# Delta rule: the old state enters the update through an identity product on TensorE, and VectorE scales the sum from PSUM

**Trace summary.** The page is one execution under the profiler, slowest core; times in us unless marked ns, Lnnn a source line. Parts: engine busy times, 40 slices in busy tenths (PEclk is TensorE's granted clock), DMA queues, the critical chain, the costliest instruction groups (busy, mean ns, idle before and its releaser), DMA issues. The chain is left out here.

```text
span 1112.7 us, 33787 instructions; the slowest of 8 cores (1096.4 to 1112.7 us)
## 1 busy us (share of the span) xinstructions
PE 992.8 (89%) x14354; PEld 950.4 (85%) x14354; DVE 775.3 (70%) x1544; ACT 537.9 (48%) x1122; POOL 376.9 (34%) x524
## 2 busy tenths in 40 slices
PE   5799799999999828698889888889988999999996
PEld 5799799999998727587888888889878999999995
DVE  5657884965354883587988978887755688886453
ACT  5342252224553324575767767656544444444452
POOL 0000679950395510433434434343340132330000
PEclk9899899999998969699999999988886899999998
DMA  7833564273453270113130101210007356556621
GB/s 198 233 96 80 126 189 140 64 181 116 138 119 95 74 167 17 38 44 100 35 88 25 46 26 27 69 36 20 4 12 219 106 187 185 180 174 191 189 88 40
DMA packets 124966, 115.84 MB, mean 104 GB/s; under 512 B 30464, under 2 KB 111488, under 8 KB 124800
## 3 DMA queue, kind: packets, MB, share of 16 engines
q1 hardware_dynamic: 124816, 113.68, 36.4%
HBM read 95.77 MB, written 16.71 MB: 101 GB/s over the span
## 5 line engine op out<-in xcount | busy, mean ns | idle before, releaser
L1015 PE MATMUL in_pp<-in_x_hi,in_w_hi 128*128 128x416 f32 (+1 forms) x352 | 132.7, 377 | 31.1 <-DVE in_w_lo L815 31.1
L1016 PE MATMUL in_pp<-in_x_lo,in_w_hi 128*128 128x416 f32 (+1 forms) x352 | 126.1, 358 | 0.0
L1017 PE MATMUL in_pp<-in_x_hi,in_w_lo 128*128 128x416 f32 (+1 forms) x352 | 126.0, 358 | 0.0
L2190 PE MATMUL rw_ring<-rw_XD,rw_Dpt 64*64 64x128 f32 (+1 forms) x1584 | 96.4, 261 | 15.6 <-DVE rw_Dpt L1900 15.1
L1015 PEld LDWEIGHTS in_pp<-in_x_hi,in_w_hi 128*128 128x128 f32 x352 | 69.1, 196 | 35.9 <-DVE in_w_lo L815 22.8
L742 ACT ACTIVATE home_zo<-in_zrow,in_rest 128x416 f32<-128x416 f32 (+1 forms) x50 | 31.8, 636 | 135.9 <-issue 82.5
L2190 PEld LDWEIGHTS rw_ring<-rw_XD,rw_Dpt 64*64 64x64 f32 x1584 | 77.9, 137 | 21.5 <-DVE rw_Dpt L1900 18.5
L815 DVE TENSOR_TENSOR in_w_lo<-home_raw,in_w_hi 128x1024 fp32r<-128x1024 f32 x38 | 56.5, 1487 | 53.6 <-ACT in_w_hi L709 53.2
L1376 PE MATMUL tail_bank<-tail_xn_hi,tail_w_hi 128*128 128x264 f32 (+1 forms) x272 | 79.5, 292 | 0.0
L1376 PE MATMUL tail_bank<-tail_xn_lo,tail_w_hi 128*128 128x264 f32 (+1 forms) x272 | 78.2, 287 | 0.0
L1376 PE MATMUL tail_bank<-tail_xn_hi,tail_w_lo 128*128 128x264 f32 (+1 forms) x272 | 78.1, 287 | 0.0
(11 more groups left out here) (443 smaller groups left out, 3291.3 us busy)
## 6 DMA issues: line engine op xcount, KB each, us to landing
home_raw<-in_w_in SPq DMA_DIRECT2D x38, 512.0 KB, 4.6
early_raw<-in_w_gate SPq DMA_DIRECT2D x15, 512.0 KB, 4.2
early_raw<-in_w_val SPq DMA_DIRECT2D x15, 512.0 KB, 3.7
scratch_zr<-home_zo SPq DMA_DIRECT2D x36, 208.0 KB, 2.4
home_raw<-in_w_down SPq DMA_DIRECT2D x8, 512.0 KB, 3.6
early_raw<-in_w_down SPq DMA_DIRECT2D x8, 512.0 KB, 3.8
home_raw<-scratch_zr SPq DMA_DIRECT2D x7, 576.0 KB, 5.2
home_raw<-in_w_gate SPq DMA_DIRECT2D x7, 512.0 KB, 4.3
```

The lines of the kernel that those rows point to most:

```text
L1015: pe.matmul(out, wh[:, k, :], of_slot(xh, x, k), start=(k == 0), stop=False)
L1016: pe.matmul(out, wh[:, k, :], of_slot(xl, x, k), start=False, stop=False)
L1017: mm = pe.matmul(out, wl[:, k, :], of_slot(xh, x, k), start=False, stop=(k == KD - 1))
L2190: last = pe.matmul(out[HALF[1 - i] if crossed else h, j, :], l[h, j], by, start=alone or (opens and n == 0 and j == 0), stop=alone or (clo ...
```

**Timings so far.**

| what | value |
|---|---|
| median of 3 runs | 1108.65 us (1105.51 to 1115.49) |
| profiled execution, its own time | 1114.46 us |
| span of its slowest core (core 2) | 1112.7 us |
| TensorE matmul busy | 992.8 us, 89% |
| VectorE busy | 775.3 us, 70% |
| ScalarE busy | 537.9 us, 48% |
| GpSimd busy | 376.9 us, 34% |
| mean granted TensorE clock, core 2 | 0.938 |
| window 470 to 831 us: TensorE, VectorE busy | 324.51, 293.01 of 361 us, clock 0.95 |

**Computes.**

```python
def _rwkv7(z, s0, w0, w2, a0, a2, g2, k_k, k_a, r_k, lnx_g, lnx_b):
    ...
    def step(S, inp):
        r_t, w_t, k_t, v_t, kk_t, a_t = inp
        sa = jnp.einsum('bhvk,bhk->bhv', S, -kk_t)
        S = (S * w_t[:, :, None, :] + sa[..., None] * (kk_t * a_t)[:, :, None, :]
             + v_t[..., None] * k_t[:, :, None, :])
        return S, jnp.einsum('bhvk,bhk->bhv', S, r_t)

    tm = lambda t: jnp.moveaxis(t, 1, 0)
    s_last, y = lax.scan(step, s0, (tm(r4), tm(w4), tm(k4), tm(v4), tm(kk), tm(a4)))
    ...
```

**Patch.** A new step Sv multiplies the old state by the identity mask and opens the accumulation in the PSUM bank; S, whose products are the same as before, then closes it. Sv is placed alone in TensorE's order: of chunk b at the start of the round, of chunk a directly before S. The bank is taken from the ring when Sv is sent. S waits for the end of Sv, since it writes into the same bank. The VectorE step Sadd is gone; S on VectorE takes the place of Sadd in the order and multiplies the sum in PSUM by the decay. It now also waits for the decays, and until the readers RH, Yv and Sv of the chunk before have read the buffer that it overwrites.

```diff
-PE_TURN = ("AqbT.b-|D2.b-|S.b-- ss X4.a-|Vt.b- ...
+PE_TURN = ("Sv.b-- AqbT.b-|D2.b-|S.b-- ss X4.a-|Vt.b- ...
-           "... Y.a- g S.a-|X32.b-|RHv.b- D2.a w+ a+ Z64.b-|RH.b- ...
+           "... Y.a- g Sv.a- S.a-|X32.b-|RHv.b- D2.a w+ a+ Z64.b-|RH.b- ...
-DVE_TURN = ("... Dt.a+ D.a+ O.a+ Sadd.a X32.b S.a Dt2.a+ ...
+DVE_TURN = ("... Dt.a+ D.a+ O.a+ S.a X32.b Dt2.a+ ...
-           "sg++ Dt8.a+ AqbT.b+ Dt2.b+ Sadd.b AqkT.b+ X4.a+ nmax++ inv++ S.b Xt.a+ ...
+           "sg++ Dt8.a+ AqbT.b+ Dt2.b+ S.b AqkT.b+ X4.a+ nmax++ inv++ Xt.a+ ...
-OPENING = {"RHv": "RH", "Yv": "Y"}
+OPENING = {"RHv": "RH", "Yv": "Y", "Sv": "S"}
-... "S": ("dve", "Sadd")}
+... "S": ("dve", "S")}
-                    elif name == "Sadd":
+                    elif name == "S":
                         after("pe", "S", t, q)
-                        for reader in ("RH", "Yv"):
+                        after("act", "decays", t)
+                        for reader in ("RH", "Yv", "Sv"):
                             after("pe", reader, *chunk_before(t, q))
-                        dve.tensor_tensor(S[1 - q][:], result(t, q, "S"), state_in(t, q)[:], ALU.add).then_inc(dve_out[q], 1)
-                    elif name == "S":
-                        after("dve", "Sadd", t, q)
-                        after("act", "decays", t)
-                        new = S[1 - q]
-                        dve.tensor_tensor(new[:], new[:], pc[t % 2][:, :, q:q + 1].to_broadcast([P, HP, C]), ALU.mult).then_inc(dve_out[q], 1)
+                        dve.tensor_tensor(S[1 - q][:], result(t, q, "S"), pc[t % 2][:, :, q:q + 1].to_broadcast([P, HP, C]), ALU.mult).then_inc(dve_out[q], 1)
-                                by = masks[h, ID] if r is None else r[h, j]
+                                of, by = [masks[h, ID] if x is None else x[h, j] for x in (l, r)]
...
-                        after("pe", {"RH": "RHv", "Y": "Yv"}[name], t, q)
+                        after("pe", {"RH": "RHv", "Y": "Yv", "S": "Sv"}[name], t, q)
+                    elif name == "Sv":
+                        if is_samples(t):
+                            until(smp_in, 16)
+                        else:
+                            after("dve", "S", *chunk_before(t, q))
+                        terms = [(None, state_in(t, q))]
```

More of the change, by code:

```diff
@@ L1441 @@
 HALF = [slice(0, HD), slice(HD, P)]
-PE_TURN = ("AqbT.b-|D2.b-|S.b-- ss X4.a-|Vt.b- AqkT.b-|D4.b- squares-- AqbT.a-|Z32.a- RHv.a- kinv X32.a-|RH.a- D8.b-|AqkT.a- bonus Z64.a- spread-- "
-           "X64t.a- X4.b-|Yv.a-|AakT.b- U.a- Z32.b-|AabT.a|Vt.a Y.a- g S.a-|X32.b-|RHv.b- D2.a w+ a+ Z64.b-|RH.b- D4.a|AakT.a X64t.b- Yv.b-|AabT.b U.b- "
+PE_TURN = ("Sv.b-- AqbT.b-|D2.b-|S.b-- ss X4.a-|Vt.b- AqkT.b-|D4.b- squares-- AqbT.a-|Z32.a- RHv.a- kinv X32.a-|RH.a- D8.b-|AqkT.a- bonus Z64.a- spread-- "
+           "X64t.a- X4.b-|Yv.a-|AakT.b- U.a- Z32.b-|AabT.a|Vt.a Y.a- g Sv.a- S.a-|X32.b-|RHv.b- D2.a w+ a+ Z64.b-|RH.b- D4.a|AakT.a X64t.b- Yv.b-|AabT.b U.b- "
            "D8.a|Y.b- centred- ")
-DVE_TURN = ("y_bonus- y_gate- bonus+ Dt.a+ D.a+ O.a+ Sadd.a X32.b S.a Dt2.a+ Xt32.b hat_b.b+ AakT.a+ X64t.b X2.a+ Dt4.a+ Dt.b+ D.b+ O.b+ ld++ L++ X3.a+ "
-           "sg++ Dt8.a+ AqbT.b+ Dt2.b+ Sadd.b AqkT.b+ X4.a+ nmax++ inv++ S.b Xt.a+ X2.b+ Dt4.b+ AqbT.a+ kkn++ X32.a+ y_inv b++ Xt32.a+ Dt8.b+ X3.b+ "
+DVE_TURN = ("y_bonus- y_gate- bonus+ Dt.a+ D.a+ O.a+ S.a X32.b Dt2.a+ Xt32.b hat_b.b+ AakT.a+ X64t.b X2.a+ Dt4.a+ Dt.b+ D.b+ O.b+ ld++ L++ X3.a+ "
+           "sg++ Dt8.a+ AqbT.b+ Dt2.b+ S.b AqkT.b+ X4.a+ nmax++ inv++ Xt.a+ X2.b+ Dt4.b+ AqbT.a+ kkn++ X32.a+ y_inv b++ Xt32.a+ Dt8.b+ X3.b+ "
            "hat_b.a++ AqkT.a+ X64t.a+ X4.b+ y_scale AakT.b+ Xt.b+ ")
@@ L1460 @@
 NBANK = 6
-LAST_READ = {"AabT": ("act", "Bt"), "AakT": ("act", "Kt"), "D4": ("dve", "X2"), "D8": ("dve", "X3"), "S": ("dve", "Sadd")}
+LAST_READ = {"AabT": ("act", "Bt"), "AakT": ("act", "Kt"), "D4": ("dve", "X2"), "D8": ("dve", "X3"), "S": ("dve", "S")}
 LAST_READ |= {n: ("act", n) for n in ("D2", "Z32", "Z64", "Vt", "RH", "U", "Y")} | {n: ("dve", n) for n in ("AqbT", "AqkT", "X4", "X32", "X64t")}
@@ L2188, in product @@
                             for i, h in enumerate(HALF):
-                                by = masks[h, ID] if r is None else r[h, j]
-                                last = pe.matmul(out[HALF[1 - i] if crossed else h, j, :], l[h, j], by, start=alone or (opens and n == 0 and j == 0),
+                                of, by = [masks[h, ID] if x is None else x[h, j] for x in (l, r)]
+                                last = pe.matmul(out[HALF[1 - i] if crossed else h, j, :], of, by, start=alone or (opens and n == 0 and j == 0),
                                                  stop=alone or (closes and n == len(terms) - 1 and j == HP - 1))
```

**Outcome.** Run time went up by 0.91%.

| kernel | median us | runs | ratio to the kernel before, 95% interval |
|---|---|---|---|
| before | 1105.59 | 1103.35 to 1128.68, 18 runs | |
| changed | 1116.36 | 1112.69 to 1178.9, 18 runs | 1.0091 (1.0076 to 1.0105) |

The change makes the kernel slower by 0.9%, some 10 us. The highest times are runs in which one die had a lower clock, which the ratio leaves out.

What follows compares the result with a forecast made beforehand. Neither engine bounds a whole round: VectorE paces about 568 to 582 us, elsewhere it waits for TensorE. +0.75 +0.1 -0.5 -0.1 = +0.25 us over 17 rounds, about +4 us, perhaps 1 more; predicted 1112 us, range 1098 to 1121.

Steps and rivals of the forecast that it cites:

- Chunk a costs about 0.75 us a round: TensorE in chunk a: unpaired identity product about 0.47 us, state product's wait for its end 0.3 us; about +0.75 us a round.
- Chunk b's product falls where TensorE waits for VectorE: TensorE in chunk b: the added identity product lands in a wait for VectorE, perhaps +0.1 us a round.
- VectorE sets the pace in chunk b's part: VectorE in chunk b: one pass removed and the scaling pass shorter, worth about 0.5 us a round.
- 0.1 us more elsewhere: Other relief in VectorE's queue, -0.1 us a round.
- The rounds with outputs add 1 us in all: Last rounds, where outputs Yv and Y are added and TensorE is busier: may add 1 us more.
- The stage after is untouched: The stage after 831 us, behind the delta-rule stage: no change.
- The rival in which the time falls to 1088 us: Waits absorb TensorE's 0.75 us, VectorE's relief saves 1.2 us a round, 21 us; faster by over 1% had chance 0.15.

**Why the prediction was right in range and direction, and where it was wrong.**

The prediction said 1112 us, 3 us over the 1108.65 us then known, within a range of 1098 to 1121. Measured were 1116.36 us against 1105.59 us: inside the range, but a loss of 10 us where 3 were forecast. The sum itself, 17 rounds of 0.25 us and up to 1 us for the last ones, comes to 1113 to 1114 us. That the time came as near as 4 us is partly luck: the forecast started from 1108.65 us, 3 us above the median of the 18 runs, while it missed the loss by 7 us. The main cause of the measured outcome is the identity product on TensorE, that of chunk a above all: put into the old kernel alone, with both VectorE passes kept, it takes the time to 1115.74 us, ratio 1.0095; without it the changed kernel is at 0.9976; with the change in chunk a alone the ratio is 1.0080, in chunk b alone 1.0008. In the following, a round is one turn of the engines' order, two chunks; the figures of a round are means of five rounds that only update the state, on 8 cores.

- **Chunk a costs about 0.75 us a round (0.47 for a product without partner, 0.3 for the wait of the state product for its end).** Right. The distance between VectorE's last step ahead of the state pass and the state pass grew from 0.76 to 1.42 us. In the trace the product's matmuls start over 0.46 us, and the state product 0.29 us after the last of them (medians). No run separated the two by its time: sending the product three products earlier removed the wait for its end but gave a later product a wait of 0.51 us for a PSUM bank. That the lack of a partner counts is in line with the Trainium skill, TensorEngine Tiling (Array Packing), Key Properties: different tiles of the array can run in parallel. The trace agrees: without a partner a product of 8 matmuls took 0.47 us (575.27 to 575.74); and where chunk a's product joined a group ahead, two of the rounds went from 20.0 to 19.3 us, though the whole kernel gained only 2 to 4 us by it.
- **Chunk b's product falls where TensorE waits for VectorE and costs perhaps 0.1 us.** Right as to the place, for the rounds that only update the state: TensorE's wait for VectorE's transpose there was, in one round each,

```profile
614.06 0.27 PE L2190 MATMUL rw_ring<-rw_XD,rw_Dpt 64*64 64x64 f32 x1 [1.14 <-DVE rw_Dpt L1900]
```

```profile
617.76 0.27 PE L2186 MATMUL rw_ring<-rw_XD,rw_Dpt 64*64 64x64 f32 x1 [0.52 <-DVE rw_Dpt L1900]
```

in the kernel before and in the changed one (1.11 and 0.51 us on average). The 0.1 us itself is below what the runs can tell: with the change in chunk b alone a round took 20.02 us against 19.78, of which 0.21 us were more breaks on TensorE that no semaphore explains.

- **VectorE sets the pace in chunk b's part, so its relief there is worth 0.5 us a round, and 0.1 us more elsewhere.** Wrong, and the step that failed: the relief brought nothing in these rounds. VectorE was busy without a gap there, but that was no proof that its work set the pace. The scaling pass stood between the reciprocal and the step that uses it, kkn, which also needs a product of TensorE in between. VectorE before:

```profile
615.39 0.95 DVE L1852 RECIPROCAL rw_n<-rw_n 128x128 f32<-128x128 f32 x1
616.26 0.63 DVE L1933 TENSOR_TENSOR rw_S<-rw_S,rw_pc 128x256 f32<-128x256 f32 x1
616.81 0.43 DVE L1904 STREAM_TRANSPOSE rw_Xt<-rw_XD 128x256 f32<-128x256 f32 x1
...
617.83 0.64 DVE L1861 TENSOR_TENSOR rw_p_kkn<-home_raw,rw_side 128x512 f32<-128x512 f32 x1
```

TensorE's answer to the reciprocal, before:

```profile
616.40 1.09 PE L2140 MATMUL rw_side<-rw_n,home_zo 64*64 64x128 f32 x16
```

VectorE in the changed kernel:

```profile
619.18 0.95 DVE L1852 RECIPROCAL rw_n<-rw_n 128x128 f32<-128x128 f32 x1
620.05 0.39 DVE L1904 STREAM_TRANSPOSE rw_Xt<-rw_XD 128x256 f32<-128x256 f32 x1
...
621.38 0.69 DVE L1861 TENSOR_TENSOR rw_p_kkn<-home_raw,rw_side 128x512 f32<-128x512 f32 x1 [0.29 <-issue]
```

The transpose Xt comes 0.55 us earlier after the reciprocal, but kkn only 0.24 us (2.44 before, 2.20 now), with a wait of 0.29 us in front of it: TensorE's product, 1.09 us long, ended at 617.49, so VectorE had only 0.34 us to gain. So it was in all 40 rounds looked at (five on each of 8 cores): the product ends 2.10 us after the reciprocal's start in both kernels, and kkn starts 0.34 us after that end before, 0.10 us now. The last 0.2 us are gone further on: counted from chunk a's state pass, VectorE's first step for the next block's chunk a comes at 18.19 us before and at 18.18 us now. With the single pass kept and the identity product left out, so with TensorE's load as it was, the rounds took 19.80 against 19.78 us.

- **The rounds with outputs add 1 us in all.** Wrong in size, the term of the sum that was mis-sized. The last four rounds went from 97.2 to 101.5 us. There the single pass without the product brings 1.7 us (95.5) and the product with both passes kept costs 5.5 us (102.7). On core 5 the distance from one state pass of chunk a to the next grew from 26.3 to 28.0 us in one of them. TensorE has little to absorb it with there: of its waits for VectorE's transposes, 12 in the stage on that core, none lies in these rounds. About 0.9 us of the growth are breaks without a semaphore (1.0 us before, 1.9 us now, means of 8 cores).
- **The stage after is untouched.** Right: from the last state pass to the end of the span it takes 276.4 us before and 276.3 us now (medians of cores 4 to 7).
- **The rival in which the time falls to 1088 us**, with TensorE's additions absorbed and VectorE's relief in full, did not come: the run with the relief and no added product reached 1102.94 us.

The stage accounts for some 7 of the 10 us (from the first to the last state pass of chunk a 346.3 us before and 353.3 us now, medians of 8 cores). The first five rounds differ by more between cores (103 to 110 us) than between the kernels (medians of 106.8 us in both), and the rest was not traced.

**What to carry to other kernels.**

A gapless engine is not yet the pace: before you count a removed step as gain, look for a wait that it covered, such as the round trip of a result through another engine, and subtract what that leaves. Work moved to TensorE is cheap where TensorE waits anyway, as chunk b's product in the state-only rounds, and may be so beside a partner in other tiles, which was seen in some rounds; directly ahead of the product that accumulates on it, it costs its length and the wait for its end. Opening a bank of a ring earlier also moves the wait of whoever needs that bank next.

**What the runs showed of the hardware that was not expected.**

- A VectorE pass with both inputs in SBUF took far longer when GpSimd was at work beside it. The scaling pass of the kernel before took between 360 and 2612 ns on 8 cores. Its 79 executions with no GpSimd instruction beside them took 360 to 426 ns, and all 171 that took over 450 ns had one. The other 14 beside a GpSimd instruction took 414 to 424 ns, so not every overlap delays it. The longest, on core 4:

```profile
815.82 2.35 POOL L1821 TENSOR_TENSOR early_w_lo<-early_raw,early_w_hi 128x1024 fp32r<-128x1024 f32 x1
```

```profile
815.84 2.61 DVE L1933 TENSOR_TENSOR rw_S<-rw_S,rw_pc 128x256 f32<-128x256 f32 x1
```

  GpSimd's instruction ends at 818.17, the pass 0.28 us later, and 0.28 us is also the median of what the other long passes took beyond their overlap with GpSimd. The single pass of the same size, with one input in PSUM, took 376 to 426 ns in all 264 executions, 206 of them beside a GpSimd instruction. The Trainium skill, VectorE: DVE Perf Modes, "Two Vector instructions with no wait between them", says that an instruction with two SBUF tensor inputs reads the second one through an interface shared with GpSimd. The trace agrees with these numbers; no run took GpSimd's work away.
- TensorE has breaks inside the stage with no semaphore behind them ("issue"): 7.3 to 12.9 us in all on a core of the kernel before, the longest 4.5 us, and 7.3 to 12.2 us in the changed kernel. Their places shift when the order of products does. With chunk a's product in the group ahead there were 0.3 us more of them in a round, which took part of what hiding it should have brought.
